# Moving the last S5 gate block from between the branch blocks to right behind the gated linear unit

**Profile.** How to read it: one execution, slowest core, us unless ns; L and a number is a source line. 1 busy time by engine, 2 the same in 40 slices (tenths; PEclk the granted TensorE clock), 3 DMA queues, 4 the chain that set the end, 5 groups by cost and what they waited for, 6 DMA issues and landing times.

```text
span 1980.2 us, 30741 instructions
## 1 busy us (share of the span) xinstructions
PE 1955.4 (99%) x11867; PEld 1619.8 (82%) x11867; DVE 963.6 (49%) x1433; ACT 915.8 (46%) x1561; POOL 1084.7 (55%) x1356
## 2 busy tenths in 40 slices
PE   7999999999999999999999999999999999999998
PEld 6788788888888888888887877888798888888887
DVE  5887778846143321211258787787631532211212
ACT  6755555345445442423355646353553544333323
POOL 4564554946835454646464555368585445545451
PEclk9999999999999999999999999999999999999999
DMA  5422323333422333333343233233343233333331
GB/s 174 121 76 79 83 80 92 86 105 108 145 86 80 98 96 96 97 99 97 96 99 78 76 86 81 76 91 87 113 138 112 74 93 100 97 96 96 98 99 70
DMA packets 196686, 190.72 MB, mean 96 GB/s; under 512 B 23674, under 2 KB 190140, under 8 KB 196156
## 3 DMA queue, kind: packets, MB, share of 16 engines
q1 hardware_dynamic: 195964, 186.66, 32.2%
q10 hardware_dynamic: 576, 2.10, 0.3%
HBM read 184.51 MB, written 3.15 MB: 95 GB/s over the span
## 4 chain that ended last, share of the span: by engine, by line
PE 92%; DVE 3%; ACT 3%; issue 1%; DMA 0%; SPq 0%; DVEq 0%; ACTq 0%
PE gemm L640 84%; PE mix L640 7%; DVE work L1811 1%; DVE work L1820 1%; ACT w_hi L1318 1%; PE mix L1214 0%; DMA work<-in_x_dram 0%; ACT work_split L1469 0%; PE mix L1110 0%; DVE work L2202 0%; ACT work L1433 0%; ACT work L1434 0%; DMA w_raw<-in_w_in_dram 0%; SPq L503 0%; PE mix L881 0%
## 5 line engine op out<-in xcount | busy, mean ns | idle before, releaser
L633 POOL TENSOR_TENSOR w_lo<-w_raw,w_hi 128x256 fp32r<-128x256 f32 x676 | 563.6, 834 | 867.3 <-ACT w_hi L1318 866.8
L640 PE MATMUL gemm<-work_split,w_hi 128*128 128x512 f32 (+1 forms) x2064 | 604.0, 377 | 2.8 <-ACTq L1409 2.8
L640 PE MATMUL gemm<-h_hi,w_hi 128*128 128x512 f32 x1440 | 568.6, 395 | 1.5 <-DVE h_lo L1820 1.5
L634 POOL TENSOR_TENSOR w_lo<-w_raw,w_hi 128x256 fp32r<-128x256 f32 x676 | 567.1, 839 | 0.0
L640 PE MATMUL gemm<-h_hi,w_lo 128*128 128x512 f32 x1440 | 560.9, 390 | 0.0
L640 PE MATMUL gemm<-h_lo,w_hi 128*128 128x512 f32 x1440 | 560.8, 389 | 0.0
L1318 ACT ACTIVATE w_hi<-w_raw 128x512 fp32r<-128x512 f32 x676 | 384.8, 623 | 236.5 <-DMA w_raw<-in_mlp_w_dram 186.3
L640 PEld LDWEIGHTS gemm<-work_split,w_hi 128*128 128x128 f32 x2064 | 378.5, 188 | 74.0 <-ACTq L1409 3.7
L640 PE MATMUL gemm<-work_split,w_lo 128*128 128x512 f32 (+1 forms) x1032 | 388.0, 376 | 0.0
L640 PEld LDWEIGHTS gemm<-h_hi,w_hi 128*128 128x128 f32 x1440 | 270.3, 188 | 66.2 <-issue 6.6
L640 PEld LDWEIGHTS gemm<-h_hi,w_lo 128*128 128x128 f32 x1440 | 270.3, 188 | 57.1
(11 more groups left out here) (312 smaller groups left out, 1651.8 us busy)
## 6 DMA issues: line engine op xcount, KB each, us to landing
w_raw<-in_mlp_w_dram SPq DMA_DIRECT2D x256, 256.0 KB, 2.6
w_raw<-in_w_in_dram SPq DMA_DIRECT2D x208, 256.0 KB, 2.7
w_raw<-in_xattn_w_kv_dram SPq DMA_DIRECT2D x64, 256.0 KB, 2.9
w_raw<-in_w_branch_dram SPq DMA_DIRECT2D x32, 256.0 KB, 2.6
w_raw<-in_w_out_dram SPq DMA_DIRECT2D x32, 256.0 KB, 2.6
w_raw<-in_xattn_w_q_dram SPq DMA_DIRECT2D x32, 256.0 KB, 2.7
w_raw<-in_xattn_w_o_dram SPq DMA_DIRECT2D x32, 256.0 KB, 2.7
w_raw<-in_w_in_dram SPq DMA_DIRECT2D x32, 128.0 KB, 4.0
```

Source lines behind the costliest of these rows:

```text
L633: pool.tensor_tensor(lo[:, 0:half], raw[:, 0:half], hi[:, 0:half].bitcast(F32), ALU.subtract)
L634: pool.tensor_tensor(lo[:, half:], raw[:, half:], hi[:, half:].bitcast(F32), ALU.subtract).then_inc(split_ready, 1)
L640: return pe.matmul(o, w, a, start=start, stop=stop, skip_group_check=True)
```

**Timings so far.**

- median of 3 runs: 1981.47 us (1980.79 to 1982.21)
- span of the profiled execution: 1980.2 us
- PE (TensorE matmul) busy: 1955.4 us, 99%
- DVE (VectorE) busy: 963.6 us, 49%
- ACT (ScalarE) busy: 915.8 us, 46%
- POOL (GpSimd) busy: 1084.7 us, 55%
- granted TensorE clock: 9 in all 40 slices, on a scale of tenths on which 9 is 90% or more

**Reference program.**

```python
ys = s5_ssm(s_u, ...)
glu_val, glu_gate = jnp.split(jax.nn.gelu(ys) @ s5_w_glu + s5_b_glu, 2, axis=-1)
y_c = glu_val * jax.nn.sigmoid(glu_gate)
...
gates = jax.nn.sigmoid(gate_cols).reshape(bsz, s, N_BRANCH, D_MODEL)
branch_outs = (y_a, y_b, y_c, y_d)
merged = jnp.zeros((bsz, s, D_MODEL), f32)
for n in range(N_BRANCH):
    merged = merged + gates[:, :, n, :] * (branch_outs[n] @ w_branch[n])
return merged @ w_out
```

**Change tried.** The last gate block of S5, `gate2_3`, moves in the order of blocks from between branch blocks 2 and 3 to right behind `glu`. Gate block 2 is no longer cut by `glu`, which follows it whole. Four branch blocks now follow each other, with `out0` behind them. The tanh of `gate2_3` goes to a tile of its own, `R(14, 2)`, in place of the shared `gate_t`, and ScalarE's order of reading follows: gate block 2, glu, gate block 3, then the high parts of `merged`. The order of the weight units changes with that of the blocks.

```diff
-                                    "gate2_0", "gate2_1", "gate2_2", "glu", "branch2_0", "branch2_1", "branch2_2", "gate2_3", "branch2_3")]
+                                    "gate2_0", "gate2_1", "gate2_2", "glu", "gate2_3", "branch2_0", "branch2_1", "branch2_2", "branch2_3")]
...
     UNIT[_name] = len(UNITS)
-    if _name == "glu":
-
-        UNITS[-1:] = [("glu", 0), ("glu", 1), UNITS[-1]]
-        UNIT["glu"] = len(UNITS) - 3
-        continue
     UNITS += [(_name, n) for n in range({"full": 4, "wide": 8, "glu": 2, "branch": 1, "none": 0}[_kind])]
 NUNIT = len(UNITS)
-GLU_AT = 3
...
-        GATE_AHEAD = {(2, 1): R(10, 2), (2, 2): R(12, 2), (0, 1): R(30, 2)}
+        GATE_AHEAD = {(2, 1): R(10, 2), (2, 2): R(12, 2), (2, 3): R(14, 2), (0, 1): R(30, 2)}
...
-                    u = u0 + un + (2 if name == "gate2_2" and un >= GLU_AT else 0)
+                    u = u0 + un
...
-                block = gate_parts(2, 2)
-                some(block, GLU_AT)
+                gate_gemm(2, 2)
                 s, used = psum_set("glu")
...
-                rest(block)
-                for c in range(3):
+                gate_gemm(2, 3)
+                for c in range(4):
                     branch_gemm(2, c)
-                gate_gemm(2, 3)
-                branch_gemm(2, 3)
...
-                        act.wait_ge(*of_layer(th_used, th_n[0] - {(2, 3): 5, (0, 2): 3}.get((n, c), 1)))
+                        act.wait_ge(*of_layer(th_used, th_n[0] - {(0, 2): 3}.get((n, c), 1)))
...
-                feed_past("gate2_2")
+                gate(2, 2)
+                feed_past("glu")
                 s, used = psum_set("glu")
                 for j in range(2):
...
-                gate(2, 2)
+                gate(2, 3)
                 for c in range(4):
-                    if c == 3:
-                        gate(2, c)
-                    else:
-                        feed_past(f"branch2_{c}")
+                    feed_past(f"branch2_{c}")
```

**Estimate beforehand.** The prediction took TensorE, busy for 99% of the span, to bound the kernel. Per layer, -1.4 + 2.4 + 1.35 = +2.35 us, +4.7 us in all, gave 1986.2 us, with a range of 1983.6 to 1988.4 us.

**Outcome.** The edit hardly moved the run time (+0.28%).

The kernel after takes 1987.19 us (median of 7 runs, 1986.72 to 1987.88), the kernel before 1981.65 us in the same comparison (7 runs, 1980.79 to 1982.37); the profiled executions span 1984.9 and 1980.2 us. The ratio is 1.0028, with a 95% interval of 1.0018 to 1.0037: 5.5 us slower.

The account below looks back on a forecast made before the run.

Parts of the forecast that it names:

- the main cause: In the four branch blocks TensorE takes 10.9 us; VectorE is slower and begins its sixth product only at +13.3.
- the second wait: In out0, started at +13.35: it asks for low part 4 at +18.8, ready about +20.1, another 1.3 us.
- the three terms of the sum: Per layer: -1.4 us ahead of the first branch block, +2.4 at out0's banks, +1.35 for low parts within out0.
- The wait taken away: Between gate block 2's last quarter and the first branch block: the wait goes wholly, -1.4 us per layer.
- The wait for PSUM banks: At the start of out0: it wants branch block 2's banks at +10.9, gets them at +13.35, 2.4 us wait.
- weights would be split in time: In the changed stretch: weights should still be split in time, with about 1 us to spare.
- a slow clock with a full price: Rival for ten matmuls inside out0's wait: slow clock costs extra, 1.7 us less per layer, about 1983.8 us; no chance given.

**Why the prediction was right, and which step of it was not.**

The prediction was 1986.2 us, in a range of 1983.6 to 1988.4, and slower with a chance of 0.69. The kernel took 1987.19 us against 1981.65, +5.5 us where +4.7 was forecast. The direction and the main cause held. One step, the second wait, did not come as told; and each of the three terms of the sum came out larger than forecast, which in part cancelled.

**The main cause: four branch blocks in a row outrun VectorE, and out0 waits behind its queue.** TensorE needs 10.9 us for the four blocks. VectorE needs 20.4 us from the start of the first until it has made low part 4 of `merged`, which the third of the four weight units of out0 multiplies; without a wait that unit would start 16.3 us after the first branch block. It started 20.76 us after it in the kernel after, 20.51 us with TensorE kept busy inside the wait, 20.50 us with two idle PSUM banks given to out0, and 20.49 us with gate block 3 moved alone. The waits lie differently in all four, and the end is the same within 0.3 us. When 1.4 us was taken out of VectorE's queue, by making four of the low parts over 64 columns in place of 512, the layer became 1.5 us shorter and the kernel 2.9 us faster. In the kernel before, gate block 3 stood between the branch blocks, and these 10.9 us of work without VectorE let it catch up.

**The wait taken away was the one named, and worth 1.7 us per layer, not 1.4.** The prediction said that the wait between the last quarter of gate block 2 and the first branch block would go. It did: measured from the S5 output to the first branch block, less the 10.88 us of the moved block, the stretch went from 23.30 to 21.73 us. That is 1.57 us; the 1.41 us of the view of waits leave out 0.16 us, because they count from the end of a matmul and matmuls overlap. Another 0.17 us lay behind the wait, where the first matmuls were slower (the 120 from the first branch block to the third unit of out0 took 27.37 us, and 27.20 at the usual pace). With gate block 2 still cut by glu the wait was back in both layers, and the kernel took 1990.38 us, 3.2 us more than the kernel after.

**The wait for PSUM banks came as told, and a small one ahead of it was missed.** The prediction had out0 start 13.35 us after the first branch block, 2.4 us late; it started 13.53 us after it, 2.65 us late. This could be read from before, because VectorE's work between the same two points is the same sequence there. Some of the closeness is luck: VectorE began 0.13 us earlier than forecast, and its first add into `merged` took 1.12 us, where the same add of before took 0.80. Branch block 3 was to start with 0.2 us to spare and had none: it lost 0.24 us of the 2.65, too short a stop for the view of waits to show it. That weights would be split in time came true; no wait of TensorE in this stretch is for them.

**The step that failed is the second wait.** The prediction had TensorE wait 1.35 us for low part 4, two units into out0. The profile of the kernel after has no such wait. TensorE's clock fell to half, 1.2 GHz of 2.4 GHz, for 3.4 us behind the wait for banks, and its first 24 matmuls of out0 took 7.23 us in place of 5.44. They ended 0.35 us after low part 4 was ready, so the wait had no time left to appear. The term measured 1.79 us in place of 1.35. With ten extra matmuls inside the wait for banks the clock stayed full, the forecast wait appeared (1.59 us from one start to the next, 1.36 us more than the usual 0.23), and the kernel took 1986.77 us, not the 1983.8 us that a slow clock with a full price would have given back. So the slow clock is not why the kernel is slower. It delays the third unit of out0 by 0.25 us more than the wait that it hides, and over the whole stretch almost nothing is left of that: 91.45 us with the slow clock, 91.40 without, since behind a wait the first matmuls are slower.

**The sum.** Forecast were -1.4, +2.4 and +1.35, in all +2.35 us per layer. By the starts of matmuls in the trace it was -1.74 (1.57 and 0.17), +2.65 and +1.79, in all +2.70 us. The whole stretch measured +2.70 us in the first layer and +2.68 in the second.

**What VectorE's pace is made of.** The page "VectorE: DVE Perf Modes" of the Trainium skill, section on the TRN2 errata, gives (N+151)/0.96 ns for an add of two fp32 tensors. For 512 columns that is 691 ns, and the shortest adds into `merged` here took 0.69 us. Others took up to 1.12 us in the kernel after. The long ones overlap GpSimd's splits of weights, as the add of 1.12 us at 432.79 does with these two (GpSimd's timeline of the kernel after):

```profile
431.92 0.74 POOL L627 TENSOR_TENSOR w_lo<-w_raw,w_hi 128x256 fp32r<-128x256 f32 x1 [1.97 <-ACT w_hi L1309]
432.63 0.73 POOL L628 TENSOR_TENSOR w_lo<-w_raw,w_hi 128x256 fp32r<-128x256 f32 x1
```

That is in line with the page "SBUF — State Buffer" of the Trainium skill, section "SBUF: two separate sides", by which a VectorE operation with two SBUF inputs and a GpSimd operation that reads SBUF lock each other out of a shared pair of ports. No run here moved those splits to test it, so this cause is not shown. The adds of the same stretch before took 0.69 to 0.98 us, so the forecast from its rows held most of this already.

**What to carry to other kernels.**

A block of TensorE work that needs nothing from VectorE is a place to catch up; before moving it, follow VectorE's queue from the first block of the new run to the last thing that TensorE needs from it, not only to the first wait. If two waits stand behind the same queue, removing the first gives nothing: with banks of its own, out0 only waited later, and the kernel took 1989.1 us in place of 1987.2, most of it for a slow clock of 1.6 us that nothing covered in one layer. The Trainium skill advises, on its page "Perfetto Trace Analysis", section "Optimizing Tensor Performance", to rotate independent groups of matmuls through different PSUM banks so that the reading of one overlaps the next; more banks did not help here, as VectorE fell behind over all four blocks: low part 4 was ready 20.4 us after the start of four branch blocks that are 10.9 us of TensorE's time.

A wait costs more than the view of waits gives for it. Here 1.41 us in the view were 1.74 us of TensorE's time. And two blocks between which the view shows no wait can still have lost time: compare the starts of the matmuls (here 0.29 us in place of 0.23, and 0.24 us lost in all).

When a slow clock follows a wait, ask what the lost time would have met. Here it met a wait of nearly the same length.

**What the runs showed of the hardware.**

A wait of 2.2 to 2.3 us made TensorE's clock fall in some places and not in others. It fell to about 0.50 in both layers of the kernel after (2.26 and 2.29 us) and in one of two with banks of its own for out0 (2.20 us); it stayed at 1.00 in the other one (2.23 us) and in both layers with gate block 3 moved alone (2.26 us each). These are idle times in the view of waits. It stayed at 1.00 behind waits of 1.41 us in the kernel before and of 1.57 us with shorter low parts. In the first layer of the kernel after the slow stretch began 1.5 us after work had started again and lasted 3.4 us; in the second it began at once. Its price, where nothing covered it, was 1.6 us. The Trainium skill tells in "TensorE: Matmul & The Clock Gate", Part 1, that the block which sets the clock looks at times of its own, which do not start with the kernel. The scatter here fits that, and no run here shows where those times lie.

Behind the waits of this stretch TensorE's first matmuls were slower, at a granted clock of 1.00 too. The third started 0.57 us after the first in place of 0.45: behind the wait of 1.41 us of before (421.67 to 422.24) and behind that of 1.20 us with ten matmuls inside the wait for banks (451.04 to 451.60).
